# The sample's cached keys transposed by transfers within SBUF in place of TensorE

**Profile.** The page is one execution under the profiler, slowest core; times in us unless marked ns, Lnnn a source line. Parts: engine busy times, 40 slices in busy tenths (PEclk is TensorE's granted clock), DMA queues, the critical chain, the costliest instruction groups (busy, mean ns, idle before and its releaser), DMA issues.

```text
span 2055.3 us, 31254 instructions; the slowest of 8 cores (2034.4 to 2055.3 us)
## 1 busy us (share of the span) xinstructions
PE 1882.0 (92%) x11792; PEld 927.2 (45%) x11792; DVE 865.9 (42%) x1499; ACT 646.1 (31%) x1170; POOL 127.9 (6%) x187
## 2 busy tenths in 40 slices
PE   5599875899899999999989999999989999999996
PEld 2344343455434454544444444445533444444454
DVE  3245432454535124233257667454552423314136
ACT  2456725466521210101121222256642110110115
POOL 2000000001011010000010000100111000000000
PEclk8799977999999999999999999999999999999999
DMA  9734252444593654442052000624556533023004
GB/s 172 154 105 105 58 100 34 67 68 62 80 131 42 94 81 68 67 74 32 1 93 32 1 2 6 103 42 65 77 76 112 80 55 62 1 32 63 1 1 166
DMA packets 114334, 136.92 MB, mean 67 GB/s; under 512 B 8261, under 2 KB 78125, under 8 KB 114157
## 3 DMA queue, kind: packets, MB, share of 16 engines
q0 software_dynamic: 90640, 99.76, 32.9%
q1 hardware_dynamic: 21597, 32.96, 5.8%
q10 hardware_dynamic: 1952, 2.21, 0.3%
HBM read 212.66 MB, written 14.58 MB: 111 GB/s over the span
## 4 chain that ended last, share of the span: by engine, by line
PE 82%; ACT 4%; DVE 4%; DMA 4%; issue 3%; SPq 2%; ACTq 1%; POOL 0%; DVEq 0%; POOLq 0%
PE pb L696 76%; SPq L480 2%; DMA slots<-w_up 2%; PE pb L1126 1%; DVE hA L1845 1%; ACT hA L1390 1%; DMA W<-ck 1%; PE pb L1023 1%; PE pb L926 1%; DMA W<-conv_a_w 1%; PE pb L1146 0%; PE pb L1116 0%; DMA KT<-x_p 0%; DVE W L1925 0%; DVE hA L1907 0%
## 5 line engine op out<-in xcount | busy, mean ns | idle before, releaser
L696 PE MATMUL pb<-hA,slots 128*128 128x512 bf16 x4480 | 994.0, 382 | 24.7 <-DVE hA L1845 7.6
L696 PEld LDWEIGHTS pb<-hA,slots 128*128 128x128 bf16 x4480 | 437.2, 99 | 552.0 <-issue 49.9
L2128 DVE TENSOR_TENSOR W<-W,pb 128x512 bf16<-128x512 f32 x168 | 115.3, 687 | 482.7 <-PE pb L696 482.7
L1656 ACT ACTIVATE W<-pb 128x512 f32<-128x512 f32 x168 | 100.3, 597 | 684.8 <-PE pb L696 684.8
L696 PE MATMUL pb<-W,slots 128*128 128x512 bf16 x1408 | 309.2, 381 | 3.7 <-DVE W L2204 3.7
L2149 DVE TENSOR_TENSOR xT<-xT,pb 128x512 f32<-128x512 f32 x256 | 172.5, 686 | 109.2 <-PE pb L696 108.6
L696 PEld LDWEIGHTS pb<-W,slots 128*128 128x128 bf16 x1408 | 137.1, 98 | 168.4 <-issue 7.8
L1845 DVE SCALAR_TENSOR_TENSOR hA<-xT,prm,W 128x512 bf16<-128x512 f32 x192 | 131.6, 746 | 131.6 <-ACT W L1411 131.6
L1860 DVE TENSOR_TENSOR xT<-xT,pb 128x512 f32<-128x512 f32 x128 | 84.8, 684 | 77.5 <-PE pb L696 77.5
L696 PE MATMUL pb<-slots 128*128 128x512 bf16 x512 | 114.1, 382 | 0.0
L1390 ACT ACTIVATE hA<-xT 128x4096 bf16<-128x4096 f32 x24 | 86.8, 3615 | 14.2 <-DVE xT L1860 11.1
(11 more groups left out here) (281 smaller groups left out, 1460.6 us busy)
## 6 DMA issues: line engine op xcount, KB each, us to landing
W<-ck POOLq DMA_DIRECT2D x32, 512.0 KB, 6.2
W<-cv POOLq DMA_DIRECT2D x32, 512.0 KB, 7.1
slots<-w_gate POOLq DMA_DIRECT2D x12, 768.0 KB, 10.3
slots<-w_up POOLq DMA_DIRECT2D x12, 768.0 KB, 15.4
slots<-w_down POOLq DMA_DIRECT2D x6, 1536.0 KB, 23.5
W<-W SPq DMA_DIRECT2D x96, 67.5 KB, 2.7
slots<-w_in_odd POOLq DMA_DIRECT2D x10, 512.0 KB, 11.4
slots<-wq_x POOLq DMA_DIRECT2D x8, 512.0 KB, 11.1
```

The costliest lines, as they stand in the source:

```text
L696: inst = p.e.matmul(out, lhsT=l, rhs=r, start=start and i == 0, stop=stop and i == n - 1)
L1656: p.e.activation(out=silu_buf(p), in_=bk(("g", l, f, t))[:, :], func=AF.Silu).then_inc(*T.tick("a_silu", (l, f, t), frees=("g", l, f, t)))
L2128: p.e.tensor_tensor(out=act[:, f - g_first(g), t, :], in0=silu_buf(p), in1=bk(("u", l, f, t))[:, :], op=ALU.mult).then_inc(*T.tick("v_act" ...
```

**Timings so far.**

| What | Value |
|---|---|
| Time, median of 3 runs | 2058.14 us |
| Profiled execution's own time | 2056.85 us |
| Its span on the slowest core | 2055.3 us |
| Spans of the 8 cores | 2034.4 to 2055.3 us |
| TensorE matmul busy | 1882.0 us, 92% of the span |
| VectorE, ScalarE, GpSimd busy | 865.9, 646.1 and 127.9 us |
| TensorE's share of the chain that ended last | 82% |
| Mean granted TensorE clock of that core | 0.952 |

**Task.**

```python
def _cross_attn(h, k, v, wq, wo):
    n, t, _ = h.shape
    q = (h @ wq).reshape(n, t, X_HEADS, X_HEAD_DIM)
    s = jnp.einsum('nthd,nmhd->nhtm', q, k).astype(jnp.float32) * (X_HEAD_DIM ** -0.5)
    a = jax.nn.softmax(s, axis=-1).astype(v.dtype)
    o = jnp.einsum('nhtm,nmhd->nthd', a, v).reshape(n, t, D_MODEL)
    return o @ wo

def _trunk(x, mem_k, mem_v, hist_a, hist_b, hist_d, pos0, W):
    for layer in range(DEPTH):                    # DEPTH = 2
        h = _rmsnorm(x, W['norm_mix'][layer])
        ...                                       # even or odd mixer, x = x + ...
        h = _rmsnorm(x, W['norm_x'][layer])
        x = x + _cross_attn(h, mem_k[layer], mem_v[layer], W['wq_x'][layer], W['wo_x'][layer])
        h = _rmsnorm(x, W['norm_ffn'][layer])
        x = x + _swiglu(h, W['w_gate'][layer], W['w_up'][layer], W['w_down'][layer])
    y = _rmsnorm(x, W['norm_final'])

y_sample = _trunk(x_sample, cache_mem_k, cache_mem_v, ...)   # x_sample (128, 1, 1024), cache_mem_k (2, 128, 256, 4, 256)
```

**Modification.** The 16 transposes of a sample, the two PSUM banks and the two copies go. SP issues two transposing transfers per sample instead, each from one half of `KV` straight into one half of `KTs`, once the keys have landed and the scores of the sample before are done. TensorE's scores wait for the second of them, and GpSimd's queue loads the next keys into a buffer once the transfers out of it have landed. The generators keep their steps.

```diff
@@ sp_prog
                 e.dma_start(out=dst, in_=tok[i % 2][0:n, :]).then_inc(*T.land("d_otok%d" % (i % 2), key))
+            sp_skt(p, 0)
             for q in range(8):
...
             e.dma_start(out=o_pd[:, :], in_=toko[0][0:2, :]).then_inc(*T.land("d_otok0", "pd"))
+            sp_skt(p, 1)
             p.wait_ge("m_out", ("a1", S))
...
+        def sp_skt(p, l):
+
+            if l == 0:
+                p.wait_ge("m_conv", (3, 3))
+            else:
+                p.wait_ge("m_out", ("m1", 3, 7))
+            for n in range(NS):
+                p.wait_ge("d_kv%d" % (n % 2), ("k", l, n))
+                if n:
+                    p.wait_ge("m_ss", (l, n - 1))
+                for mc in range(2):
+                    p.e.dma_start_transpose(out=KTs[:, :, mc * 128:(mc + 1) * 128], in_=KV[n % 2][:, mc, :]).then_inc(*T.land("d_skt", (l, n, mc)))
@@ pool_cache
                 if n >= 2:
-                    p.wait_ge("m_skt", (layer, n - 2))
+                    p.wait_ge("d_skt", (layer, n - 2, 1))
...
                 if n < 2:
-                    p.wait_ge("m_skt", (layer, 14 + n))
+                    p.wait_ge("d_skt", (layer, 14 + n, 1))
@@ pe_attn_sample
             def scores(n):
 
-                p.wait_ge("a_skt", (l, n))
-                p.wait_ge("v_skt", (l, n))
+                p.wait_ge("d_skt", (l, n, 1))
...
                 if n:
                     scores(n - 1)
-                p.wait_ge("d_kv%d" % (n % 2), ("k", l, n))
-                for mc in range(2):
-                    b = p.bank(("skt", l, n, mc))
-                    for ec in range(8):
-                        i = e.transpose(out=bf(b)[:, ec * 128:(ec + 1) * 128], in_=KV[n % 2][:, mc, ec * 128:(ec + 1) * 128], identity=ident_b[:])
-                    i.then_inc(*T.tick("m_skt", (l, n, mc)))
-                T.tick("m_skt", (l, n), 0)
                 yield
@@ act_attn_sample
             for n in range(NS):
-                if n:
-                    p.wait_ge("m_ss", (l, n - 1))
-                p.wait_ge("m_skt", (l, n, 0))
-                e.activation(out=KTs[:, :, 0:128], in_=bf(T.bank_of["skt", l, n, 0]).rearrange("p (a t) -> p a t", t=128), func=AF.Copy).then_inc(
-                    *T.tick("a_skt", (l, n), frees=("skt", l, n, 0)))
                 yield
@@ dve_attn_sample
             for n in range(NS):
-                if n:
-                    p.wait_ge("m_ss", (l, n - 1))
-                p.wait_ge("m_skt", (l, n, 1))
-                e.tensor_copy(out=KTs[:, :, 128:256], in_=bf(T.bank_of["skt", l, n, 1]).rearrange("p (a t) -> p a t", t=128)).then_inc(
-                    *T.tick("v_skt", (l, n), frees=("skt", l, n, 1)))
                 yield
```

More of the change, by code:

```diff
@@ L54 @@
     "m_prm", "m_mem", "m_hist", "m_kv", "m_x", "m_rms", "m_even", "m_conv", "m_ln", "m_pool", "m_out", "m_tok", "m_kt",
-    "m_q", "m_s", "m_pt", "m_o", "m_skt", "m_ss", "m_sp", "m_so", "m_sot", "m_g", "m_u", "m_d", "m_oddu", "m_v", "m_gate", "m_odd", "m_y", "m_kv1", "m_kt1",
+    "m_q", "m_s", "m_pt", "m_o", "m_ss", "m_sp", "m_so", "m_sot", "m_g", "m_u", "m_d", "m_oddu", "m_v", "m_gate", "m_odd", "m_y", "m_kv1", "m_kt1",
     "a_mem", "a_stg", "a_x", "a_sq", "a_ln", "a_rstd", "a_sig", "a_zb", "a_cab", "a_csq", "a_lnt", "a_lny", "a_pooly", "a_tok", "a_kt",
-    "a_q", "a_p", "a_pt", "a_o", "a_skt", "a_sexp", "a_sot", "a_silu", "a_u", "a_vr", "a_vs", "a_gc", "a_ysq", "a_yr", "a_kv1",
+    "a_q", "a_p", "a_pt", "a_o", "a_sexp", "a_sot", "a_silu", "a_u", "a_vr", "a_vs", "a_gc", "a_ysq", "a_yr", "a_kv1",
     "v_const", "v_prm", "v_hist", "v_h", "v_ht", "v_add", "v_zh", "v_za", "v_sconv", "v_lnt", "v_lny", "v_pool", "v_pooled", "v_zbh",
-    "v_max", "v_rec", "v_pn", "v_qm", "v_skt", "v_smax", "v_spn", "v_pm", "v_act", "v_vst", "v_vn", "v_vt", "v_vb", "v_yg", "v_sg", "v_gd",
+    "v_max", "v_rec", "v_pn", "v_qm", "v_smax", "v_spn", "v_pm", "v_act", "v_vst", "v_vn", "v_vt", "v_vb", "v_yg", "v_sg", "v_gd",
     "v_dc", "v_dy", "v_ys", "v_y", "v_kt1", "v_vp1",
@@ L151 @@
     matmul = transpose = activation = tensor_tensor = tensor_scalar = scalar_tensor_tensor = tensor_copy = op
-    memset = affine_select = iota = reciprocal = tensor_reduce = bn_stats = bn_aggr = dma_start = op
+    memset = affine_select = iota = reciprocal = tensor_reduce = bn_stats = bn_aggr = dma_start = dma_start_transpose = op
 class Real:
@@ L162, in __init__ @@
         self.dma_start = e.dma_start
+        if "sp" in names:
+            self.dma_start_transpose = e.dma_start_transpose
         if "pe" in names:
```

**Forecast.** TensorE was taken to set the pace in the two scoring stretches: 2058 us before, less 42 us of removed work, plus 129 us of waiting for transfers into the one KTs, gave 2145 us, range 2020 to 2500.

**After the run.** Change in run time: +2.1%.

The changed kernel took 2104.32 us in the median, the kernel before 2056.04 us beside it. The ratio is 1.0214, 95% interval 1.0185 to 1.0243, or some 44 us slower (38 to 50). Two of the five runs of the changed kernel and one of the five of the kernel before fell into a slower state of the chip, and the ratio leaves them out. The profiled execution spans 2093.7 us on core 3.

What follows compares the result with a forecast made beforehand.

Steps and rivals of the forecast that it cites:

- What is taken off TensorE: Stretches scoring the sample's keys: 16 transposes a sample go, 35 us for 32 samples plus 7 us issue idle: 42 us.
- 7 us of idle time ahead of them: Ahead of the removed transposes: a guess that 7 of 11.5 us of issue idle on TensorE go.
- The time of a pair: A sample's two transposing transfers into KTs: estimated 5.7 us each, 11.3 us a pair.
- 88 ns a packet: SP queue before the change: 1907 us for 21597 packets, applied to a transfer's 1024 rows of 256 B.
- the load of the DMA engines: Scoring stretches: key loads already take 0.48 and 0.39 of the DMA engines while the transfers run.
- The number of waits: Scores in the two stretches: TensorE waits some 4.3 us in about 30 steps, +129 us.
- the mean step of about 7 us: Between a sample's scores and the next: about 7 us are left without the transposes to hide the transfers.
- That key buffers come free later: Key loads on GpSimd's queue: buffers come free later, but a load lands in 6.2 us and has two steps.

**Why the prediction was right in kind and wrong in size.**

The prediction named the mechanism: one KTs, a pair of transfers that starts when the scores end and must land before the next scores, and a TensorE that waits in order. It forecast 2145 us, 87 us slower. Measured were 2104 us, a ratio of 1.0214, some 44 us slower. The main cause is that wait: TensorE stood 67.2 us in front of the scores until the transposing transfers had landed, and behind some of these waits it ran at half its clock for a while, which cost another 15 us. Point by point:

- **What is taken off TensorE: 42 us forecast, 34 measured.** With no transfers at all, and scores on another tile of the same shape, the kernel took 2022.11 us, ratio 0.9835 to before. The forecast was 35 us of transposes and 7 us of idle time ahead of them. In the profiled executions TensorE's busy time fell by 26.2 us (1882.0 to 1855.8) and its idle time by 8.6. So the idle time was guessed about rightly, and the busy time of the transposes' group overstated what would go; why, the runs do not show.
- **The time of a pair: 11.3 us forecast, some 7.7 measured; this is the step that failed.** The prediction took 88 ns a packet, the mean of the SP queue's packets, for rows of 256 B. But those packets held 1526 B in the mean (32.96 MB in 21597). The queue's share rose from 5.8% of 2055.3 us to 11.0% of 2093.7 us on 16 engines, which is 1778 us of engine time for 67584 packets more: 26 ns each. 1056 packets on 16 engines are then 1.7 us a transfer and 3.5 us a pair. In a typical wait it took 7.65 us from the end of the scores to the next, of which 1.24 us were an issue and 6.17 us the rest until the landing. The 4.3 us of waiting a step were 3.5 us (67.2 us in 19 waits).
- **Why 3.5 us became 7.7: for the most part the key loads.** With the key loads of samples 2 to 15 left out, the transfers landed in 3.2 us instead of 6.6 in the median, a typical cycle from scores to scores was 5.06 us instead of 8.07, the wait 33.1 us instead of 67.2, and the kernel took 2054.43 us in a single run, some 46 us less. With one tile the two start together: one landing lets the next key load go and, by way of the scores, the next transfers (landed at 408.12 us, load issued at 408.64, transfers at 408.94). The loads themselves landed in 6.2 us in the median before and after: the transfers bore the delay. The prediction named the load of the DMA engines (0.48 and 0.39; it became 0.84 and 0.85), but put no time on it. Of the 33.1 us that remained, 23.8 are three waits with loads of weights or values under way; that these are the cause was not tried.
- **The number of waits: 30 forecast, 19 measured.** The prediction held the mean step of about 7 us against one figure, and forecast 129 us of waiting; 67.2 were measured. But steps differ: those with 7.78 us and more of prompt work between two scores often hid the transfers, and shorter ones mostly did not. That the forecast pointed the right way was in part luck: with the 8.07 us of a measured cycle in its own sum, 30 steps would wait 1.1 us each, and 32 us less 42 would have made the kernel faster, at some 2048 us.
- **The clock was not in the sum.** The same 11280 matmuls were busy 1870.7 us in the changed kernel and 1855.8 us in the one without transfers, and nearly all of the difference lies in the two stretches, where the granted clock was 0.88 and 0.91 instead of 0.97 and 1.00. Not every wait lowered it: behind one of 2.4 us it stayed at 1.00, and with two tiles in turn, eight waits of 25.7 us in all left the matmuls at 1855.6 us. Behind a wait of 4.09 us it was 0.50, 1.2 instead of 2.4 GHz, for the next 4.5 us of work. The Trainium skill, "TensorE: Matmul & The Clock Gate", part 1, has these two levels, with the lower one after idle time; this trace agrees.
- **That key buffers come free later was thought harmless.** With one tile it was: no key load lies on the chain of waits in the two stretches. With two tiles in turn it no longer was. The kernel came back to the time of before (ratio 0.9988), with a wait of 25.7 us, and in its chain key load and transfers take turns on one key buffer: 6.93 us of load, then 4.47 us of transfer, then the next load. The DMA engines were 1.02 and 0.98 busy in the two stretches.

The account: 67 us of waiting and 15 us of low clock, less 34 us, are +48 us; the interval of the ratio says 38 to 50. Between the profiled executions it is 38.4 us, as some 9 us of the waiting took the place of other idle time. That little else is in it is shown by the kernel with two tiles and without the key loads of samples 2 to 15: all 64 transfers run, TensorE waits 2.2 us, and it takes 2021.99 us, as the one that makes no transfers (2022.11). So both the single tile and the key loads are needed for the loss: taking away either brings the kernel to 2054 to 2057 us, and taking away both brings the whole gain.

The Trainium skill, "DMA: Bandwidth & Descriptors", section "Issuing engines are not separate DMA queues", says that transfers run on the same 16 engines and interleave, whoever issued them. The landing of 6.6 us in the changed kernel and 3.2 us without the key loads agrees. How the packets of the two take turns on an engine was not tried.

**What to carry to other kernels.**

When work moves from the engine that sets the pace to a transfer, hold the whole cycle against the work between two uses, step by step and not in the mean: release, issue, landing beside the traffic that is there, semaphore. Against short steps it needs a second destination tile, and a source buffer that is reloaded only after the transfer needs slack of its own. A wait of TensorE can cost more than its length (here 4.5 us of work at half the clock behind 4.09 us of waiting), so look at the clock of the matmuls behind it. And a price per packet is not to be carried to packets of another size and kind: here 88 ns in the mean at 1526 B, 26 ns at some 250 B.

**What the runs showed of the hardware.**

A transposing transfer of 256 KB within SBUF went as 1056 packets, 248 B each in the mean. In a stretch of the kernel without key loads, where almost nothing else used the DMA engines (405 to 480 us), the queue's row reads packets, MB and share of the 16 engines:

```profile
q1 hardware_dynamic: 21779, 5.41, 44.7%
```

5.41 MB in 44.7% of 75 us are about 161 GB/s while the engines work, 25 ns a packet on one engine. The Trainium skill, "Advanced Engine Details and Errata", section "X-Bar Transpose (TRN2)", calls transposing transfers as fast as ordinary ones and expects 350 to 400 GB/s. Here it was less than half of that, and the measurement decides.

SP itself took 1.2 us to issue a transfer at the least. The median was 1.87 us in the changed kernel, 1.33 us without the key loads, and 1.29 us with two tiles and the key loads, so the loads alone do not make it longer. At 1.2 us or more an issue, the two transfers of a sample start one behind the other and not together.
